# A hybrid encoder trunk: four split-weight slots and a ring of four raw granules in place of three and six

**Trace summary.** One profiled execution on the slowest core, in us unless ns is written; L12 is line 12 of the kernel. 1 busy time (PEld: TensorE's weight loads), 2 busy tenths in 40 slices (PEclk: granted clock), 3 DMA queues, 4 the chain that ended last, 5 costly groups with the idle time before them and its releaser, 6 DMA issues.

```text
span 1082.2 us, 13286 instructions
## 1 busy us (share of the span) xinstructions
PE 1036.8 (96%) x5144; PEld 862.3 (80%) x5144; DVE 903.1 (83%) x888; ACT 657.0 (61%) x548; POOL 126.9 (12%) x92
## 2 busy tenths in 40 slices
PE   2999999999999999999989999999999999999997
PEld 1998886787788888888778898998678888888885
DVE  6987879868989989899866688676789998998986
ACT  4843355445777777777745443344657777777774
POOL 0283012000000000001002345321000000000100
PEclk9999999999999999999989999999999999999999
DMA  9967788762999989999956765647449999899992
GB/s 373 418 266 316 319 328 360 271 248 77 378 355 386 374 316 405 367 377 382 376 195 240 327 251 195 273 190 277 156 158 368 358 390 379 316 398 381 378 383 81
DMA packets 48290, 335.01 MB, mean 310 GB/s; under 512 B 5467, under 2 KB 5723, under 8 KB 8802
## 3 DMA queue, kind: packets, MB, share of 16 engines
q1 hardware_dynamic: 46786, 329.38, 77.9%
q0 software_dynamic: 576, 1.60, 0.7%
q10 hardware_dynamic: 864, 3.15, 0.7%
HBM read 330.41 MB, written 4.19 MB: 309 GB/s over the span
## 4 chain that ended last, share of the span: by engine, by line
PE 81%; DVE 10%; issue 3%; DMA 3%; ACT 3%; POOL 0%; SPq 0%; DVEq 0%; ACTq 0%; POOLq 0%
PE ps L693 30%; PE ps L413 17%; PE ps L718 16%; PE ps L498 9%; DVE w_low L302 3%; DMA ring<-stream_dram 2%; DVE ring L1251 2%; PE ps L472 1%; PE ps L703 1%; ACT w_high L294 1%; PE ps L859 1%; PE ps L479 1%; PE ps L607 1%; DVE rt L1468 1%; PE ps L551 1%
## 5 line engine op out<-in xcount | busy, mean ns | idle before, releaser
L302 DVE TENSOR_TENSOR w_low<-ring,w_high 128x2048 fp32r<-128x2048 f32 x260 | 603.7, 2329 | 107.1 <-ACT w_high L294 104.8
L294 ACT CAST w_high<-ring 128x2048 fp32r<-128x2048 f32 x260 | 496.4, 1913 | 213.4 <-DMA ring<-stream_dram 48.5
L693 PE MATMUL ps<-w_high,h_high 128*128 128x512 f32 x504 | 158.2, 395 | 0.0
L693 PE MATMUL ps<-w_high,h_low 128*128 128x512 f32 x504 | 156.0, 391 | 0.0
L693 PE MATMUL ps<-w_low,h_high 128*128 128x512 f32 x504 | 135.1, 390 | 0.0
L693 PEld LDWEIGHTS ps<-w_low,h_high 128*128 128x128 f32 x504 | 94.6, 188 | 20.2
L693 PEld LDWEIGHTS ps<-w_high,h_low 128*128 128x128 f32 x504 | 94.6, 188 | 20.1
L693 PEld LDWEIGHTS ps<-w_high,h_high 128*128 128x128 f32 x504 | 92.2, 188 | 17.4
L718 PE MATMUL ps<-w_high,piece_high 128*128 128x512 f32 x256 | 80.3, 392 | 0.0
L718 PE MATMUL ps<-w_high,piece_low 128*128 128x512 f32 x256 | 79.7, 390 | 0.0
L1169 POOL TENSOR_TENSOR ada_acc<-ada_acc,ring 128x1024 f32<-128x1024 f32 x16 | 51.9, 3244 | 234.2 <-DVE ada_acc L1240 163.5
(11 more groups left out here) (221 smaller groups left out, 1348.0 us busy)
## 6 DMA issues: line engine op xcount, KB each, us to landing
ring<-stream_dram SPq DMA_DIRECT2D x308, 1024.0 KB, 7.1
y_kept_dram<-scratch ACTq DMA_DIRECT2D x6, 512.0 KB, 8.9
rows<-gate_bias_dram SPq DMA_DIRECT2D x4, 512.0 KB, 9.4
x<-x_dram SPq DMA_DIRECT2D x1, 1024.0 KB, 9.5
out_dram<-xn SPq DMA_DIRECT2D x4, 256.0 KB, 2.5
area<-decay_dist_dram SPq DMA_DIRECT2D x1, 512.0 KB, 12.8
rows<-final_g_dram SPq DMA_DIRECT2D x1, 512.0 KB, 4.6
const<-const_dram SPq DMA_DIRECT2D x1, 384.0 KB, 12.0
```

Of the source, the lines that this page charges most:

```text
L294: act.copy(w_high[:, m % SPLIT], ring[:, n % RING]).then_inc(high_ready, 1)
L302: dve.tensor_tensor(w_low[:, m % SPLIT], ring[:, n % RING], w_high[:, m % SPLIT].bitcast(F32), ALU.subtract).then_inc(low_ready, 1)
L693: last = pe.matmul(ps[:, 2 * (e % 2) + h, :], a[:, k, (g % 2) * P:(g % 2 + 1) * P], w[:, m % SPLIT, kc, h * 512:(h + 1) * 512], start=(k = ...
```

**Old kernel.**

| what | us |
|---|---|
| median of three runs | 1082.97 |
| the profiled execution, its span | 1084.04, 1082.2 |
| TensorE busy | 1036.8 (96%) |
| VectorE busy | 903.1 (83%) |
| ScalarE busy | 657.0 (61%) |
| one cast to the high part (L294), mean of 260 | 1.913 |
| DMA share and rate, 350 to 440 us (experts of layer 0) | 0.94, 367 GB/s |
| TensorE busy in the first 30 us | 9.44 |
| TensorE busy from 30 us on to 75 | 44.70 of 45.00 |
| TensorE busy 145 to 350 us | 201.12 of 205.00 |
| TensorE busy 700 to 960 us | 254.24 of 260.00 |

**Reference program.**

```python
for i in range(DEPTH):                       # DEPTH = 2
    mod = c_act @ w_ada[i] + b_ada[i]
    sh1, sc1, g1, sh2, sc2, g2 = [m[:, None, :] for m in jnp.split(mod, 6, axis=-1)]
    h = _rmsnorm(x, norm_g[i, 0]) * (1 + sc1) + sh1
    ...                                      # y: retention (i = 0) or gated MLP (i = 1) of h
    x = x + g1 * y
    h = _rmsnorm(x, norm_g[i, 1]) * (1 + sc2) + sh2
    x = x + g2 * _grouped_moe(h, router_w, router_b, moe_w_gate_up[i], moe_w_down[i])
return _rmsnorm(x, final_g)

def _grouped_moe(h, router_w, router_b, w_gate_up, w_down):
    ...                                      # one group per token, two experts in it: gates
    for e in range(N_EXPERTS):
        gu = t @ w_gate_up[e]                # 1024 x 1024
        hid = jax.nn.silu(gu[:, :D_EXPERT]) * gu[:, D_EXPERT:]
        y = y + gates[:, e:e + 1] * (hid @ w_down[e])
```

**Modification.** Raw slots go from six to four and split slots from three to four, so that splitting runs three granules ahead; the memory taken is the same (6 + 2 x 3 and 4 + 2 x 4 slots). The places of the last ada granules of layer 0, and the first casts and subtractions, follow the new lead. The loads of three small tables wait for the first gated-MLP granule to be used. `turn_hid(0)` and its two followers move from after granule 4 to after granule 5 of a group, and in the last third of the gated MLP all products with the mixture come ahead of the later pieces.

```diff
-RING = 6
-SPLIT = 3
+RING = 4
+SPLIT = 4
 LEAD = SPLIT - 1
...
-    dense(24 + 8, ada(range(2, 8)), (4, 6, 8, 10, 12, 13, 14, 15, 16, 17, 18, 19, 20, 21, 22, 23) + 4 * (26,) + (27, 28, 29, 30))
+    dense(24 + 8, ada(range(2, 8)), (4, 6, 8, 10, 12, 13, 14, 15, 16, 17, 18, 19, 20, 21, 22, 23) + 4 * (24 + LEAD,) + (28, 29, 30, 31))
...
             sp.wait_ge(x_ready, 2 * TT)
+            sp.wait_ge(w_used, M_GM + 1)
             sp.dma_start(rows[:, FINAL_ROW, :], final_g.to_broadcast([P, D])).then_inc(row_s[4], 16)
...
-                        if s == 4:
+                        if s == 5:
                             turn_hid(0)
...
+            keep_going(0, 2)
             turn_xn(2)
...
-            h_of(0, h_ret, True, {1: 1, 3: 2})
+            h_of(0, h_ret, True, {1: 1, 3: 2, 5: 3})
...
-                        if s in (4, 10, 16, 20):
-                            e = {4: 0, 10: 1, 16: 2, 20: 3}[s]
+                        if s in (5, 10, 16, 20):
+                            e = {5: 0, 10: 1, 16: 2, 20: 3}[s]
                             act.wait_ge(hid_turned, g * PER_GROUP + (N_EXPERTS * layer + e + 1))
...
-            h_of(0, h_ret, True, {0: 1, 2: 2})
+            h_of(0, h_ret, True, {0: 1, 1: 2, 3: 3})
...
-                def piece(kp):
+                def products(kp):
                     for c in (2 * kp, 2 * kp + 1):
                         dve.wait_ge(group_act, 4 * i + kp + 10)
                         dve.wait_ge(mix_taken, 8 * i + c + 1)
                         dve.tensor_tensor(u_t[:, c, :], u_t[:, c, :], mixed(c), ALU.mult).then_inc(z_ready, 1)
+                def piece(kp):
+                    if i < 2:
+                        products(kp)
                     dve.wait_ge(piece_high_s, 8 + 4 * i + kp + 1)
...
+                if i == 2:
+                    products(0)
                 piece(0)
+                if i == 2:
+                    for kp in (1, 2, 3):
+                        products(kp)
```

More of the change, by code:

```diff
@@ L952, in _ @@
                         step(m + LEAD)
[L953 to L962, removed]
+                    if m == 0:
+                        act.wait_ge(decay_s, 16)
+                        act.wait_ge(lg_ready, 3)
+                        act.wait_ge(xn_turned, 4)
+                    if m < 2:
+                        for h in (2 * m, 2 * m + 1):
+                            if h >= 2:
+                                act.wait_ge(decay_ready, h - 1)
+                            act.activation(prob[:, h, :], dist[:, 0, :], ACT.Exp, scale=lg[:, 5, h:h + 1])
+                            act.activation(scratch[:, h % 2, :], dist[:, 1, :], ACT.Exp, scale=lg[:, 5, HEADS + h:HEADS + h + 1])\
+                               .then_inc(dist_ready, 1)
                 if i < 2:
```

**Estimate beforehand.** TensorE was taken to set the pace inside expert groups, 2.73 us a granule. Gains of 5.4 + 2 + 1 us less losses of 1 + 3 + 1 us made it 3.4 us faster, 1079.5 us, range 1068 to 1092 us.

**Outcome.** The kernel now needs 7.0% more time.

The changed kernel takes 1158.78 us in the median (1156.3 to 1164.81, four runs) against 1083.67 us of the kernel before beside it (1082.22 to 1085.03): the ratio is 1.0701, with a 95% interval of 1.0654 to 1.0749. The profiled execution has a span of 1154.5 us, 72.3 us more than before.

The account below looks back on a forecast made before the run.

Parts of the forecast that it names:

- the ring's cost: Four raw slots in place of six: a loss of 1 us in the experts, 3 us in retention, 1 us at the start.
- a slot's turn: Raw slot held for load, cast and subtraction, 11.3 us; four slots renew a granule every 2.8 us, just about TensorE's 2.73 us.
- the ada work: In retention, where ada granules share the ring, slots held longer by it were to cost 3 us.
- Loads were to land sooner with fewer in flight: In the experts, sooner loads and one more split granule were to hold the pace, at a loss of 1 us.
- The gain at the start of the experts: TensorE follows VectorE's subtractions there; a longer split lead puts it one granule further, 2.7 us per layer, 5.4 us in all.
- The later transposition: First hidden tile transposed a granule later in expert groups: removes a 4.2 us wait over eight groups, half counted, 2 us.
- the new order of products: Last gated-MLP products: shortens a ping-pong between ScalarE and VectorE, a gain of 1 us.
- The rival: Ring paces 192 expert granules at 2.8 us, holds up retention some 8 us: 1096 us; slower by over 0.2% had 0.33.

**Why the prediction was wrong.**

- **The main cause is the ring of four raw slots.** With six slots turned into four and nothing else changed, the kernel took 1166.88 us against 1082.86 us, 84 us more; with the new orders alone at six slots it took 1072.68 us, 10.2 us less. The change is these two together and a fourth split slot, 1158.78 us, and the fourth split slot added nothing that could be told from zero (1161.37 us with three).
- **The size of the ring's cost failed.** The prediction put what the smaller ring loses at 5 us: 1 us at the start, 1 us in the experts and 3 us in retention; the gated MLP had no term. Against the kernel with the new orders and six slots, the changed kernel loses 42.0 us in start and retention (278.0 - 236.0), 24.7 us in the gated MLP (247.8 - 223.1), and 9.8 and 6.7 us in the two expert stages. In the gated MLP, where ada granules share the ring too, casts wait 72.0 us for loads after the change, where none waited before; 4.9 of the 24.7 us go away where the table loads are not held back, and how the rest divides is open.
- **The step behind it: a slot's turn was counted without its queue.** The turn was taken as load, cast and subtraction, 7.1 + 1.9 + 2.3 = 11.3 us, over four slots 2.8 us. That was held to be just about TensorE's pace of 2.73 us. In a starved stretch of the experts four turns measured 12.1 us each, 3.0 us a granule. In retention the ada work belongs to the turn as well, since VectorE does it between two subtractions and the loads are issued in one fixed order; the prediction named it but put 3 us to it without a sum. One turn there measured load 8.30, cast 1.91, subtraction 2.29 and ada 4.59 us, 17.5 us with the issue, 8.8 us for a dense and an ada granule where TensorE needs 5.5 us. That is why half of the loss lies in start and retention.
- **Loads were to land sooner with fewer in flight; in the experts, where this was to hold the pace, they hardly did.** The median load went from 8.0 to 6.8 us in start and retention, but from 7.0 to 7.0 and from 7.2 to 7.0 us in the two expert stages, and from 7.1 to 6.8 us over the whole. Where slots come free close together the loads still leave in a bunch: of four that were issued within 2.7 us in retention, the last landed after 10.96 us. The shortest load of the trace took 4.6 us. The Trainium skill, "DMA: Bandwidth & Descriptors", section "Anatomy of one DMA", gives a fixed 2.0 us and the bytes at 436 GB/s, for the GpSimd path; by that a 1 MB load alone is 4.4 us, an estimate from the page, and the trace's shortest, from SyncE's queue, is near it.
- **The gain at the start of the experts rested on a misread row.** The prediction had TensorE follow VectorE's subtractions there, so that a split lead one granule longer would win 2.7 us in each layer, 5.4 us in all. The time line before (start us, us, engine, idle time and its releaser in brackets) shows whom TensorE waited for:

```profile
271.78 2.29 DVE L302 TENSOR_TENSOR w_low<-ring,w_high 128x2048 fp32r<-128x2048 f32 x1
...
272.38 0.87 PEld L693 LDWEIGHTS ps<-w_low,h_high 128*128 128x128 f32 x4
...
273.98 0.74 DVE L1637 SCALAR_TENSOR_TENSOR area<-area,slot_gates,ps 128x512 f32<-128x512 f32 x1
...
274.78 0.42 PEld L703 LDWEIGHTS ps<-const,area 128*128 128x128 f32 x4 [1.53 <-DVE area L1637]
```

  TensorE had begun its products with the low part of granule 4 while VectorE was still at the subtraction of 271.78 us, which served a later granule. It waited 1.53 us for the hidden tile, whose product stood behind that subtraction in VectorE's order. A longer lead leaves a subtraction ahead of that product all the same. The later transposition helped: from the end of retention to the start of the first group's granule 6 (the line at 319.13 us below) it is 42.5 us before, 41.1 us with the new orders, six raw and three split slots, and 41.1 us with four raw slots, with three split slots as with four. In the changed kernel:

```profile
307.66 11.03 PE ps L694 x48
319.13 5.50 PE ps L694 x24
```

- **The later transposition was put at 2 us, the new order of products at 1 us.** With six slots the first won 1.4 us at one of the two expert starts and the expert stages stayed within 0.4 us; the second won 5.2 us. The filler matmuls and the held-back loads had no term, and the stretch where they act won 6.0 us. With four raw slots and three split slots all these orders together are worth 5.5 us by the medians (1161.37 us with them, 1166.88 us without), with ranges that overlap.
- **The rival named the right mechanism and too small a price.** The prediction's strongest argument for a loss was that the turn of 11.3 us does not shrink, waits for VectorE come on top and the ring paces, at 1096 us. The turn did pace, at 1158.78 us. Retention was put at 8 us there, and start and retention lost 42 us.
- **That the turn of the slots is a limit, and not the memory's rate alone, is shown:** with casts and subtractions in halves and the same loads the changed kernel took 1127.44 us, 31 us less. Only 9.2 of the 42.0 us of start and retention came back by it; that the ring causes the rest too rests on the ring sizes (with the ring alone changed, start and retention took 235.7 us with six slots, 244.0 us with five and 275.6 us with four) and on the chain of the trace. The Trainium skill, "Perfetto Trace Analysis", section "Optimization Strategy", says that a gap which keeps coming back on the engine that should be full can mean too few buffers; the trace agrees, with ScalarE waiting 142 times for a load, 303.3 us, and TensorE busy 54.55 us of 70 in a stretch that it had filled.

**What to carry to other kernels.**

Before slots are moved from one ring to another, add up one slot's whole turn from rows (issue in the loads' own order, load as it lands in company, every engine that reads the slot, in that engine's own order) and divide by the slots, for each stage apart; where that comes near the consumer's pace the step is a cliff: six, five and four slots took 1082.86, 1092.12 and 1166.88 us. Where slots are short, shortening the time for which each is held can pay even if it makes engines busier. And a subtraction that stands in the chain before TensorE's run is not yet what TensorE waited for: look at the waiting instruction's own releaser.

**What the runs showed of the hardware that was not expected.**

With four slots in place of six the DMA's share fell in retention, 0.66 in place of 0.79 from 75 to 145 us, yet a load from 75 to 219 us landed only a little sooner, 6.8 us in the median in place of 7.4 us. The starved TensorE also lost clock: it was granted 0.93 in that stretch in place of 1.00, as it idled between granules, and its busy time over the whole span grew from 1036.8 to 1056.4 us for nearly the same work. A few filler matmuls and held-back loads ahead of a stage, in a window with a granted clock of 0.72 before and 1.00 after, went with 6.0 us of gain. Most of it goes with the held-back loads: in the changed kernel with the fillers alone the clock there was 0.89 and the stretch took 16.4 us, with the loads held back too 1.00 and 11.6 us. Where these loads were not held back, TensorE idled 2.35 us (kernel before) and 2.76 us (fillers alone) at the stage's transposes, and the profile shows no releaser for it; with the loads held back it was 0.74 us with six slots and 0.46 us in the changed kernel. What TensorE waited for there is open.
